# Bringing the V row of a twice-used expert in once: key tables on TensorE, 11 gather slots instead of 18

**Trace summary.** One profiled execution on the slowest core, in us unless ns is written; L12 is line 12 of the kernel. 1 busy time (PEld: TensorE's weight loads), 2 busy tenths in 40 slices (PEclk: granted clock), 3 DMA queues, 4 the chain that ended last, 5 costly groups with the idle time before them and its releaser, 6 DMA issues.

```text
span 808.7 us, 5601 instructions; the slowest of 8 cores (800.1 to 808.7 us)
## 1 busy us (share of the span) xinstructions
PE 521.1 (64%) x2268; PEld 220.4 (27%) x2268; DVE 233.9 (29%) x395; ACT 72.7 (9%) x121; POOL 189.5 (23%) x137
## 2 busy tenths in 40 slices
PE   4999999999899999988664000000006666565655
PEld 1544534433456563333222000000001111111111
DVE  1011001111012110113669997777680000000001
ACT  0110110111221001012120100101000000000001
POOL 2100000000000000000655486985343232323000
PEclk9988888889999999999875555555559999999998
DMA  8999999999999999999999999999999999999992
GB/s 243 330 333 346 337 342 338 344 341 341 340 341 339 338 337 342 345 340 336 343 344 337 343 336 330 344 344 332 333 336 345 341 345 335 330 343 341 342 325 90
DMA packets 37483, 267.13 MB, mean 330 GB/s; under 512 B 4177, under 2 KB 4305, under 8 KB 5329
## 3 DMA queue, kind: packets, MB, share of 16 engines
q0 software_dynamic: 18432, 134.23, 48.5%
q1 hardware_dynamic: 18946, 132.29, 48.3%
q10 hardware_dynamic: 80, 0.26, 0.2%
HBM read 266.24 MB, written 0.52 MB: 330 GB/s over the span
## 4 chain that ended last, share of the span: by engine, by line
PE 48%; another core or an unknown queue 30%; DMA 21%; DVE 1%; issue 1%; ACT 0%; SPq 0%
DMA w_raw<-weights 20%; PE ps_g L907 16%; PE ps_g L735 14%; PE ps_g L721 8%; PE ps_t L745 3%; PE ps_x L795 2%; PE ps_s L775 2%; DMA g_row<-g_fin 1%; PE ps_g L897 1%; PE ps_x L857 1%; PE ps_x L768 0%; PE ps_t L888 0%; PE ps_s L827 0%; PE ps_x L849 0%
## 5 line engine op out<-in xcount | busy, mean ns | idle before, releaser
L907 PE MATMUL ps_g<-raw_slots,foldc 128*64 128x512 f32 x424 | 105.8, 623 | 230.3 <-DMA raw_slots<-peer_v,idx 230.3
L735 PE MATMUL ps_g<-w_raw,op 128*64 128x512 f32 x512 | 131.5, 647 | 8.5 <-DMA w_raw<-weights 8.4
L668 DVE SCALAR_TENSOR_TENSOR raw_slots<-raw_slots,n 128x2048 f32<-128x2048 f32 x52 | 118.2, 2289 | 26.5 <-DMA raw_slots<-peer_u,idx 26.1
L907 PEld LDWEIGHTS ps_g<-raw_slots,foldc 128*64 128x64 f32 x424 | 27.0, 140 | 308.5 <-issue 210.2
L275 POOL DMA_INDIRECT z_slot<-peer_u,idx x12 | 20.9, 1743 | 365.8 <-DVE idx L582 362.4
L275 POOL DMA_INDIRECT raw_slots<-peer_u,idx x52 | 94.9, 1824 | 45.9 <-issue 21.1
L275 POOL DMA_INDIRECT raw_slots<-peer_v,idx x53 | 56.6, 1068 | 105.1 <-PE ps_g L907 80.5
L721 PE MATMUL ps_g<-w_raw,xg 128*128 128x512 f32 x128 | 67.8, 696 | 10.6 <-DMA w_raw<-weights 10.6
L684 DVE TENSOR_TENSOR res<-ps_g,gfin 128x512 f32<-128x512 f32 x2 | 1.4, 691 | 196.0 <-ACT out_sq L425 195.9
L735 PEld LDWEIGHTS ps_g<-w_raw,op 128*64 128x64 f32 x512 | 35.0, 144 | 71.3 <-issue 58.0
L745 PEld LDWEIGHTS ps_t<-cst,ysb 128*128 128x128 f32 x304 | 39.0, 201 | 34.3 <-issue 32.1
(11 more groups left out here) (141 smaller groups left out, 344.1 us busy)
## 6 DMA issues: line engine op xcount, KB each, us to landing
w_raw<-weights SPq DMA_DIRECT2D x120, 1024.0 KB, 33.5
memf<-mem_f SPq DMA_DIRECT2D x1, 2048.0 KB, 36.8
x_fm<-x_win SPq DMA_DIRECT2D x4, 256.0 KB, 12.4
poolw<-pool_w SPq DMA_DIRECT2D x1, 1024.0 KB, 29.0
keyf<-keys SPq DMA_DIRECT2D x1, 1024.0 KB, 27.3
raw_slots<-peer_v,idx POOLq DMA_INDIRECT x53, 53.6
raw_slots<-peer_u,idx POOLq DMA_INDIRECT x52, 47.2
cst<-constants SPq DMA_DIRECT2D x1, 276.0 KB, 3.3
```

Source lines behind the costliest of these rows:

```text
L668: dve.scalar_tensor_tensor(rows, rows, 1.0, n3[:, :], ALU.mult, ALU.mult, accum_out=dots[:, i, k:k + 1]).then_inc(dot_ok, 1)
L735: ins = pe.matmul(bank[half, :], a, w, start=j == 0 and n < 2, stop=last and n >= 2)
L907: ins = pe.matmul(ps_g[b][s * TOK:(s + 1) * TOK, :], foldc[:, i, k], slot[m % SLOTS][:, c * COLS:(c + 1) * COLS], start=False, stop=n == T ...
```

**Starting point.**

| | before |
|---|---|
| time, median of 3 runs | 809.76 us (807.47 to 811.96) |
| the profiled execution's own time | 810.66 us |
| its span, slowest core (all cores) | 808.7 us (800.1 to 808.7) |
| granted TensorE clock, by core | 0.837 to 0.870 |
| DMA traffic of the core | 267.13 MB, mean 330 GB/s |
| busy: TensorE / VectorE / ScalarE / GpSimd | 521.1 / 233.9 / 72.7 / 189.5 us |
| last weight unit landed (chain) | 414.8 us |
| first V matmul (foldc tile) | 605.0 us |
| last V matmul | 801.1 us |

**Computes.**

```python
s = jnp.einsum('thpc,hpkc->thpk', q, sub_keys)            # 8 heads, 2 halves, 128 keys
top_s, top_i = lax.top_k(s, 16)
cand_s = top_s[:, :, 0, :, None] + top_s[:, :, 1, None, :]
cand_i = top_i[:, :, 0, :, None] * 128 + top_i[:, :, 1, None, :]
best_s, pos = lax.top_k(cand_s.reshape(T, 8, 256), 16)
idx = jnp.take_along_axis(cand_i.reshape(T, 8, 256), pos, axis=-1)
gates = jax.nn.softmax(best_s, axis=-1)
...
a = jax.nn.gelu(jnp.einsum('td,thkd->thk', x, u_table[idx]), approximate=False) * gates
h = h + jnp.einsum('thk,thkd->td', a, v_table[idx])       # each row: 2048 floats
out = rmsnorm(h, g_final)
```

**Change tried.** While the U rows come in, each use is written into a table over the two halves of the expert's number. For a tile, ScalarE makes one-hot matrices of the first and the second key (Abs of iota minus key, then Relu), the second one scaled by the use's own number plus 16,384, and TensorE accumulates their product over all 64 tiles: entry (a, b) is the sum over the uses of expert 128a + b. A lookup (matmul of the transposed first one-hot with the table, then a masked sum over 128 columns on VectorE) gives each use its entry. Where an expert has exactly two uses in the core, the later one is dropped: its V index is set out of bounds, and the gather skips it. A second table, filled with the coefficients of dropped uses, and a second lookup bring the coefficient to the kept use, where it is added into foldc at the dropped use's token. An expert with three or more uses is gathered for each, as before. The one-hot matrices and their transposes take the place of 8 of the 15 weight buffers once the weights are used, so the gathers have 11 slots (3 own, 7 weight buffers, 1 over an operand tile). The V gathers of the first 32 tiles wait until their lookups are done (after dot product 43), those of the last 32 until after dot product 60. The dense input comes in one load of 1 MB instead of four interleaved ones.

```diff
+ONE = 16384
+FOUR = 4
+SETS = TILES // FOUR
+HALF = TILES // 2
...
+GRAW = 7
+SLOTS = ZSLOTS + GRAW + 1
...
-            for c in range(4):
-                sp.dma_start(x_fm[:, 4 * c:4 * c + 4], x_win[:, 4 * c:4 * c + 4]).then_inc(x_in[c], 16)
-                load_unit(c)
-            for u in range(4, N_UNITS):
+            sp.dma_start(x_fm[:, :, :], x_win).then_inc(x_in, 16)
+            for u in range(N_UNITS):
...
                 if n < TILES:
                     pool.wait_ge(idx_ok, i + 1)
+                else:
+                    pool.wait_ge(vix_ok, j // HALF + 1)
                 if n < ZSLOTS:
 
                     pool.wait_ge(unit_done, FIRST["o"])
+                elif n < ZSLOTS + GRAW:
+                    pool.wait_ge(unit_done, N_UNITS - RAW + n - ZSLOTS + 1)
                 elif n < SLOTS:
 
-                    pool.wait_ge(unit_done, N_UNITS - RAW + n - ZSLOTS + 1)
+                    pool.wait_ge(unit_done, N_UNITS)
                 if n >= SLOTS:
                     done = n - SLOTS
                     if done < TILES:
                         pool.wait_ge(dot_ok, done + 1)
                     else:
                         pool.wait_ge(add_ok, done - TILES + 1)
-                pool.indirect_dma_start(slot[n % SLOTS], None, peer_u if n < TILES else peer_v,
-                                        bass.IndirectOffsetOnAxis(ap=idx[:, i, k:k + 1], axis=0)
-                                        ).then_inc(rows_in[n % SLOTS], 16)
-
+                if n < TILES:
+                    pool.indirect_dma_start(slot[n % SLOTS], None, peer_u,
+                                            bass.IndirectOffsetOnAxis(ap=idx[:, i, k:k + 1], axis=0)
+                                            ).then_inc(rows_in[n % SLOTS], 16)
+                else:
+                    pool.indirect_dma_start(slot[n % SLOTS], None, peer_v,
+                                            bass.IndirectOffsetOnAxis(ap=v_idx[:, j:j + 1], axis=0),
+                                            bounds_check=NE - 1, oob_is_err=False).then_inc(rows_in[n % SLOTS], 16)
...
+            def turned(s):
+                act.wait_ge(at_ps, s + 1)
+                act.activation(oat[:, FOUR * s:FOUR * s + FOUR], ps_t[s % 2][:, :].rearrange("p (n s) -> p n s", n=FOUR),
+                               ACT.Copy).then_inc(oat_ok, 1)
+            def one_hots(s):
+                uses = range(FOUR * s, FOUR * s + FOUR)
+                act.wait_ge(nab_ok, s // (SETS // PAIRS) + 1)
+                if s:
+                    act.wait_ge(oa_ok1, FOUR * s)
+                    act.wait_ge(ob_ok, FOUR * s)
+                for n in uses:
+                    for a in range(2):
+                        act.activation(dist[:, a, n % FOUR], iota[:, :], ACT.Abs, bias=nab[:, a, n:n + 1]).then_inc(dist_ok, 1)
+                act.wait_ge(dist_ok, 2 * FOUR * (s + 1))
+                for n in uses:
+                    act.activation(oa[:, n], dist[:, 0, n % FOUR], ACT.Relu, bias=1.0, scale=-1.0).then_inc(oa_ok1, 1)
+                if s >= 2:
+                    act.wait_ge(ob_used, FOUR * (s - 1))
+                for n in uses:
+                    act.activation(ob[:, s % 2, n % FOUR], dist[:, 1, n % FOUR], ACT.Relu, bias=own[:, n:n + 1],
+                                   scale=below[:, n:n + 1]).then_inc(ob_ok, 1)
+            def gone_sums(s):
+                i, uses = s // (SETS // PAIRS), range(FOUR * s, FOUR * s + FOUR)
+                if s:
+                    act.wait_ge(ob1_ok, FOUR * s)
+                    act.wait_ge(cb_ok, FOUR * s)
+                else:
+                    act.wait_ge(oa_ok1, TILES)
+                    act.wait_ge(ob_ok, TILES)
+                for n in uses:
+                    act.activation(dist[:, 0, n % FOUR], iota[:, :], ACT.Abs, bias=nab[:, 1, n:n + 1]).then_inc(dist_ok, 1)
+                act.wait_ge(dist_ok, 2 * TILES + FOUR * (s + 1))
+                for n in uses:
+                    act.activation(dist[:, 1, n % FOUR], dist[:, 0, n % FOUR], ACT.Relu, bias=1.0, scale=-1.0).then_inc(ob1_ok, 1)
+                act.wait_ge(ob1_ok, FOUR * (s + 1))
+                act.wait_ge(gone_ok, i + 1)
+                if s >= 2:
+                    act.wait_ge(cb_used, FOUR * (s - 1))
+                for n in uses:
+                    act.activation(ob[:, s % 2, n % FOUR], dist[:, 1, n % FOUR], ACT.Copy, scale=gone[:, n:n + 1]).then_inc(cb_ok, 1)
+            act.wait_ge(iota_ok, 1)
+            for b in range(2):
+                act.wait_ge(gfin_ps, b + 1)
+                act.activation(gfin[:, b], ps_t[b][:, :], ACT.Copy).then_inc(gfin_ok, 1)
+            for s in range(SETS):
+                one_hots(s)
+                if s:
+                    turned(s - 1)
+                if s == 11:
+                    gelu_gate(0)
+            turned(SETS - 1)
+            act.wait_ge(ob_used, TILES)
+            act.activation(tab[:, 0], ps_s[:, 0:P], ACT.Copy).then_inc(tab_ok, 1)
+            gelu_gate(1)
+            for s in range(SETS // 2):
+                gone_sums(s)
+            gelu_gate(2)
+            gelu_gate(3)
+            act.wait_ge(cd_used, TILES // 2)
+            act.activation(tab[:, 1], ps_t[0][:, 0:P], ACT.Copy).then_inc(tab_ok, 1)
...
+                pair = slice(TOPK * i, TOPK * (i + 1))
+                link(dve.tensor_reduce(ab[:, :, pair], match[:, :, :, :], AX, ALU.add))
+                dve.scalar_tensor_tensor(idx[:, i], ab[:, 0, pair], float(NK), ab[:, 1, pair], ALU.mult, ALU.add).then_inc(idx_ok, 1)
+                dve.tensor_scalar(nab[:, :, pair], ab[:, :, pair], -1.0, None, ALU.mult).then_inc(nab_ok, 1)
...
+            def lookup(n):
+                at_key = ps_x[n // FOUR % 3][:, n % FOUR * P:n % FOUR * P + P]
+                dve.wait_ge(lk_ps, n // FOUR + 1)
+                dve.scalar_tensor_tensor(at_key, iota[:, :], ab[:, 1, n:n + 1], at_key, ALU.is_equal, ALU.mult,
+                                         accum_out=both[:, n:n + 1]).then_inc(lk_ok, 1)
+            def twins(a):
+                dve.wait_ge(lk_ok, HALF * (a + 1))
+                u = slice(HALF * a, HALF * (a + 1))
+                dve.scalar_tensor_tensor(expert[:, u], ab[:, 0, u], float(NK), ab[:, 1, u], ALU.mult, ALU.add)
+                link(dve.tensor_tensor(other[:, u], both[:, u], own[:, u], ALU.subtract))
+                dve.tensor_copy(token_u[:, u], other[:, u])
+                dve.tensor_tensor(dropped[:, u], other[:, u], own[:, u], ALU.is_lt)
+                link(dve.tensor_tensor(kept[:, u], other[:, u], own[:, u], ALU.is_gt))
+                dve.scalar_tensor_tensor(dropped[:, u], other[:, u], float(ONE) - 0.5, dropped[:, u], ALU.is_ge, ALU.mult)
+                dve.scalar_tensor_tensor(kept[:, u], other[:, u], float(2 * ONE) - 0.5, kept[:, u], ALU.is_lt, ALU.mult)
+                link(dve.tensor_scalar(token_u[:, u], token_u[:, u], TOK - 1, None, ALU.bitwise_and))
+                link(dve.tensor_copy(token[:, u], token_u[:, u]))
+                dve.scalar_tensor_tensor(v_idx[:, u], dropped[:, u], float(NE), expert[:, u], ALU.mult, ALU.add).then_inc(vix_ok, 1)
+                link(dve.scalar_tensor_tensor(twin[:, u], token[:, u], 1.0, kept[:, u], ALU.add, ALU.mult))
...
-                dve.tensor_tensor(foldc[:, i], fold_m.rearrange("p (k t) -> p k t", k=1).to_broadcast([P, TOPK, TOK]),
-                                  coef[:, i].rearrange("p (k t) -> p k t", t=1).to_broadcast([P, TOPK, TOK]),
-                                  ALU.mult).then_inc(foldc_ok, 1)
-
+            def split(i):
+                u = slice(TOPK * i, TOPK * (i + 1))
+                dve.tensor_tensor(gone[:, u], coef[:, i], dropped[:, u], ALU.mult).then_inc(gone_ok, 1)
+                dve.wait_ge(gone_ok, i + 1)
+                link(dve.tensor_tensor(coef[:, i], coef[:, i], gone[:, u], ALU.subtract))
+                link(dve.tensor_tensor(foldc[:, i], fold_m.rearrange("p (k t) -> p k t", k=1).to_broadcast([P, TOPK, TOK]),
+                                       coef[:, i].rearrange("p (k t) -> p k t", t=1).to_broadcast([P, TOPK, TOK]),
+                                       ALU.mult))
+            def gone_sum(n):
+                if n >= HALF + TOPK:
+                    dve.wait_ge(cd_used, n - HALF - TOPK + 1)
+                dve.tensor_scalar(ob_c2[:, n % TOPK], iota[:, :], ab[:, 1, n:n + 1], gone[:, n:n + 1],
+                                  ALU.is_equal, ALU.mult).then_inc(cd_ok, 1)
+            def seconds(s):
+                dve.wait_ge(c2_ps, s + 1)
+                uses = range(FOUR * s, FOUR * s + FOUR)
+                for n in uses:
+                    at_key = ps_x[s % 3][:, n % FOUR * P:n % FOUR * P + P]
+                    ins = dve.scalar_tensor_tensor(at_key, iota[:, :], ab[:, 1, n:n + 1], at_key, ALU.is_equal, ALU.mult,
+                                                   accum_out=second[:, n:n + 1])
+                ins.then_inc(c2_ok, 1)
```

(150 more changed lines are left out.)

2 lines of the change are left out of this document (removed).

**Outcome.** New time over old: 0.9767, so faster.

The changed kernel takes 789.59 us (789.52 to 790.24, 4 runs) against 808.62 us (805.82 to 811.96, 4 runs) for the kernel before on the same chip: ratio 0.9767, 95% interval 0.9745 to 0.979, 2.3% or 19 us faster. The experiments ran on two slower chips, the first four on one where the kernel before takes 819.7 us and the last two on one where it takes 817.4 us; the DMA engines bring 335 instead of 340 GB/s there. Each is compared by its ratio to the kernel before on its own chip. The ratios leave out runs in which one die ran at a lower clock (two of the four with every V row gathered), so a median of all runs can stand higher than its ratio says.

The account below looks back on a forecast made before the run. Data movement was taken to bound the kernel wherever the change acts: 809.8 - 30 (unread V rows) + 5 (TensorE and uneven engines) + 12 (starved DMA engines) = 797 us, range 783 to 814 us.

Parts of the forecast that it names:

- The estimate of 1,240 experts with exactly two uses: V gathers: 8,192 uses spread about evenly over 16,384 experts leave some 1,240 with two uses; about 15% of V rows unread.
- the 30 us of transfers: V gathers: 10.2 MB of rows not read, at 340 GB/s, save 30 us.
- the price of the ring running dry: Before the first V matmul: DMA engines starve for about 12 us, added to the time in full.
- The length of the stretch: Around 635 to 650 us: DMA engines starve for about 12 us, as eleven slots are 34 us of transfers.
- a lag of VectorE of 22 us: Dot products: three lookups a tile fill VectorE's spare time, so its lag stays, near 22 us at the last one.
- 13 us of work: Between last dot product and first V matmul: coefficients, split, table and second lookup take about 13 us.
- The term of 5 us for TensorE and uneven engines: V stage: in the last tiles, 2.2 us each, TensorE with lookups becomes the limit; that and uneven engines cost some 5 us.
- The two terms: V stage and the wait before it: 12 us for starved DMA engines, some 5 us for TensorE's limit and uneven engines.
- The first table: During the dot products: ready at about 524 us, wanted at dot product 32 near 506 us; a stall of about 18 us.
- The other side: Later ScalarE table or dearer VectorE lookups: ring of 11 dry twice, over 30 us lost, about 818 us; slower: 0.16.

**Why the prediction was right, and where its sum was off.**

The forecast was 797 us, faster, in a range of 783 to 814; measured were 789.6 us against 808.6.

**The main cause: 1,250 of the 8,192 V rows of the profiled core (1,195 to 1,268 on the others) are not read.** The DMA engines bound the expert stages, as forecast: busy share 0.98 to 1.01 at some 340 GB/s outside one short stretch and the last 30 us. With all tables and lookups in place but every row gathered, the kernel took 1.0032 (1.001 to 1.0054) times the time of the kernel before; with the rows skipped, 0.9767 on the chip of the result and 0.9756 on a slower one. So the rows give about 22.6 us, give or take 4, and all that was added costs about 2.6 us when no row is skipped. The estimate of 1,240 experts with exactly two uses, for an even spread over 16,384, was good to 1% on the core that was read (1,250), and so were the 10.2 MB (10.24) and the 30 us of transfers (30.1 at 340 GB/s).

**The step that failed is the price of the ring running dry: 12 us forecast, and 2.6 us (0.8 to 4.4) measured with every row gathered for everything that was added.** With the rows skipped, the chain that empties the ring (second table and second lookup, ahead of the first V matmul) was worth 6.5 to 7.4 us: taken out, the stretch vanished and the ratio fell to 0.9677. What was wrong was to count lost transfers as lost time. The 16 DMA engines do not run in step: ahead of the stretch a gather's completions lay 10 to 12 us apart, and TensorE waits for the last. In the dry stretch the late engine catches up (with every row gathered the spread was 2.2 us after it), and that is given back at the end. With every row gathered, 8.0 us of lost transfers cost 2.6 us. A plain pause in the kernel before lost 11.6 us of transfers and cost 4.3 us (ratio 1.0053, 1.0029 to 1.0077). The Trainium skill's "DMA: Bandwidth & Descriptors", "Why a DMA increments its semaphore by 16 and not by 1", says that all 16 engines of a GpSimd gather finish independently and post one count each; the 16 separate completion times in these traces agree.

**The length of the stretch was forecast about right, in part by luck.** The forecast let the DMA engines starve near 635 to 650 us for about 12 us; in the trace it was about 624 to 635 us, for 10.2 us of transfers. But its terms, a lag of VectorE of 22 us and 13 us of work against 11 slots of 34 us, leave 1 us and not 12, and they came out otherwise: VectorE started its last dot product 9.5 us after the rows had landed (601.2 and 610.7 us), and 16.4 us lay between its end and the first V matmul. Two terms were missing: that gather's 16 completions averaged 593.6 us, 7.6 us ahead of the last, and the rows of the first gather into a slot that TensorE had freed landed at 637.1 us on average, 6 us after it was free.

**The term of 5 us for TensorE and uneven engines was about the right size, for one of its two reasons.** The 10.24 MB are 30.6 us at 335 GB/s. Between the kernel with every row gathered and the one with rows skipped, 22.6 of them arrive, so 8 are missing; with the emptying chain taken out, the gain is 26.5 us, so 4 are missing. Uneven engines carry it. With all rows gathered the last of the 16 completions of the last V tile came 1.1 us after their mean, with the skipped rows 7.7 us after it, and the kernel ends on the last. In the Trainium skill, "DMA: Bandwidth & Descriptors", section "The descriptor swizzle", each of the 16 engines writes a fixed set of 8 partitions of a 1 MiB transfer to 128 partitions that GpSimd issues; a skipped row would then relieve one engine only, which fits the spread seen here, though no trace names the engine of a row. TensorE was not the limit: it worked through a backlog at 2.03 us a tile with the lookup included, less than the 2.22 us that adding matmuls (1.95) and lookup (0.275) had given, and in the last tiles it waited for rows. With both uses of every pair skipped it still caught up and waited for rows from about 725 us on.

**The two terms cannot be told apart in the changed kernel itself.** The dry stretch brings the engines together and the skipped rows spread them again. On the profiled cores of the first chip the last V tile's mean completion came 21.3 us sooner than before (792.0 and 770.7 us) and the last one 21.1 us (799.7 and 778.6), which is 30.1 us of rows less 10.2 us of lost transfers and 1.3 us won at the start. Counted like this, against the kernel before, the lost transfers cost their full 10.2 us and uneven engines nothing, since the last engine's lag was there before (7.7 us) as after (7.9 us). Counted by leaving one part out at a time, the ring's part is 2.6 to 7.4 us and that of the rows 8 to 4. The sum put 17 us against the 30, and 11 were measured (30.1 less the 19.0 us gained): each part is real, but charging both in full was too much.

**Smaller steps.** The first table was forecast for 524 us with a stall of 18 us; it was copied at 515.1 us and the first lookup waited 9.9 us. A lag of VectorE during the dot products was covered by the ring: the DMA share never left 0.98 to 0.99 from 525 to 600 us. That 11 slots are deep enough was right: alone, in the kernel before, they gave 0.9994 (0.9974 to 1.0013). Not forecast was the start: with one input load the DMA engines moved 266 to 279 GB/s in the first 20 us instead of 237 to 266, about 1.3 us of transfers; it was not tried alone and is contained in the 2.6 us, so the rest of what was added costs nearer 4.

**The other side.** 818 us needed a ring that runs dry twice and loses over 30 us. It ran dry once. The chance of 0.16 stood for a later table or dearer lookups; the table came 9 us sooner than forecast, and the 64 lookups among the dot products took VectorE 0.36 us each and left it 9.5 us behind at the end.

**What to carry to other kernels.**

Where gathers bound a stage, work that finds repeated rows pays even if it loads every other engine, as long as it hides in their idle time: here 86 us more on TensorE, 74 on VectorE and 113 on ScalarE cost 2.6 us as long as every row was gathered, and 15% fewer rows of one of two tables gave 22.6 us. Price skipped rows by the last DMA engine and not by their mean, and price a dry stretch by the completion times of the 16 engines ahead of it: with equal loads, most of what the latest engine lags behind the mean one comes back. The chain between the last input of one stage and the first release of a slot in the next is what a ring has to cover, together with the lag of the last engine and the time from a freed slot to new rows; here the chain is the next thing to shorten, worth about 0.9%.

**What the runs showed of the hardware that was not expected.**

- In steady state the 16 completions of a 1 MB gather lay 5 to 14 us apart on cores with full records (7 to 14 in the kernel before), where a gather was landing every 3.1 us. After a stretch without transfers they lay 1.3 to 4 us apart and, with equal loads, stayed so to the end (1.5 to 3.4 us).
- A use skipped by its index still leaves a packet: packets under 512 B rose from 4,129 (every row gathered) to 5,379 with 1,250 rows skipped, at an unchanged 18,432 packets of queue 0. The trace has them at 4 bytes and 9 ns each (median).
- TensorE's 8 matmuls for a V tile take 1.94 us when it waits for each tile. When a backlog let it run through, they followed each other at 1.73 us a tile, and four tiles with their four lookups took 8.1 us.
- The same kernel took 1.1 and 1.4% longer on two other chips, with 335 instead of 340 GB/s, and on the one where the change was run again its ratio agreed (0.9756 and 0.9767).
